# A ring of ten landing buffers instead of six in the expert stage of a decoder trunk, four of them over dead activations

**Trace summary.** How to read it: one execution, slowest core, us unless ns; L and a number is a source line. 1 busy time by engine, 2 the same in 40 slices (tenths; PEclk the granted TensorE clock), 3 DMA queues, 4 the chain that set the end, 5 groups by cost and what they waited for, 6 DMA issues and landing times.

```text
span 1671.8 us, 26628 instructions
## 1 busy us (share of the span) xinstructions
PE 1581.5 (95%) x10040; PEld 1301.4 (78%) x10040; DVE 1058.3 (63%) x1635; ACT 839.1 (50%) x1200; POOL 1.6 (0%) x10
## 2 busy tenths in 40 slices
PE   8999999999999999799998999988999989999995
PEld 7988899999999889688743788634887536888884
DVE  6668666665476767799510899203996107998984
ACT  5236654444442665377400677103775006777772
POOL 0000000000000000000000000000000000000000
PEclk9999999999999999799999999999999999999998
DMA  8423344445443334299799999799997999998980
GB/s 333 152 102 108 120 152 177 176 163 181 161 152 126 113 116 173 82 336 361 287 422 421 413 367 362 321 422 420 383 360 297 421 421 421 362 368 322 350 334 27
DMA packets 62756, 450.68 MB, mean 270 GB/s; under 512 B 6960, under 2 KB 7088, under 8 KB 8624
## 3 DMA queue, kind: packets, MB, share of 16 engines
q1 hardware_dynamic: 62208, 447.84, 69.2%
q10 hardware_dynamic: 432, 1.23, 0.2%
HBM read 447.99 MB, written 1.05 MB: 269 GB/s over the span
## 4 chain that ended last, share of the span: by engine, by line
PE 80%; DMA 12%; DVE 4%; issue 2%; ACT 1%; DVEq 0%; SPq 0%; ACTq 0%
PE pj L1403 15%; PE pj L1405 15%; PE pj L1404 15%; DMA raw<-m_u 9%; PE tp L1403 4%; PE tp L1405 4%; PE tp L1404 4%; PE s L1403 3%; PE s L1405 3%; PE s L1404 3%; PE pj L1806 3%; DMA raw<-m_g 2%; PE s L1806 2%; PE ob L1412 1%; PE ob L1503 1%
## 5 line engine op out<-in xcount | busy, mean ns | idle before, releaser
L1268 DVE TENSOR_TENSOR w_lo<-raw,w_hi 128x1024 fp32r<-128x1024 f32 x415 | 497.9, 1222 | 55.0 <-ACT w_hi L488 48.3
L488 ACT ACTIVATE w_hi<-raw 128x1024 fp32r<-128x1024 f32 x414 | 434.3, 1060 | 134.5 <-PE s L1405 45.8
L1403 PE MATMUL pj<-x_hi,w_hi 128*128 128x272 f32 (+1 forms) x1120 | 332.4, 297 | 2.6 <-DVE x_lo L909 1.2
L1405 PE MATMUL pj<-x_hi,w_lo 128*128 128x272 f32 (+1 forms) x1120 | 323.1, 288 | 0.0
L1404 PE MATMUL pj<-x_lo,w_hi 128*128 128x272 f32 (+1 forms) x1120 | 322.1, 288 | 0.0
L481 ACT ACTIVATE w_hi<-raw 128x1024 fp32r<-128x1024 f32 (+1 forms) x186 | 192.2, 1042 | 164.1 <-PE pj L1405 164.1
L802 DVE TENSOR_TENSOR w_lo<-raw,w_hi 128x1024 fp32r<-128x1024 f32 (+1 forms) x185 | 223.2, 1208 | 31.1 <-ACT w_hi L481 30.0
L1403 PEld LDWEIGHTS pj<-x_hi,w_hi 128*128 128x128 f32 x1120 | 213.0, 190 | 7.5 <-DVE w_lo L802 2.2
L1404 PEld LDWEIGHTS pj<-x_lo,w_hi 128*128 128x128 f32 x1120 | 213.2, 190 | 0.8
L1405 PEld LDWEIGHTS pj<-x_hi,w_lo 128*128 128x128 f32 x1120 | 213.0, 190 | 0.0
L1403 PE MATMUL pj<-w_hi,xg_hi 128*128 128x512 f32 x320 | 129.5, 405 | 14.9 <-DVE xg_lo L1250 6.6
(11 more groups left out here) (297 smaller groups left out, 2352.0 us busy)
## 6 DMA issues: line engine op xcount, KB each, us to landing
raw<-m_g SPq DMA_DIRECT2D x112, 1024.0 KB, 7.5
raw<-m_u SPq DMA_DIRECT2D x112, 1024.0 KB, 7.2
raw<-m_d SPq DMA_DIRECT2D x112, 1024.0 KB, 7.5
raw<-w_in SPq DMA_DIRECT2D x40, 1024.0 KB, 4.8
raw<-f_g SPq DMA_DIRECT2D x11, 1024.0 KB, 4.8
raw<-f_u SPq DMA_DIRECT2D x11, 1024.0 KB, 4.8
raw<-w_out SPq DMA_DIRECT2D x8, 1024.0 KB, 4.8
raw<-f_d SPq DMA_DIRECT2D x8, 1024.0 KB, 4.9
```

Of the source, the lines that this page charges most:

```text
L488: act.activation(ring(w_hi, i, k, c), src, ACT.Copy).then_inc(hi_done, 1)
L1268: dve.tensor_tensor(ring(w_lo, i, k, c), src, ring(w_hi, i, k, c).bitcast(F32), ALU.subtract).then_inc(lo_done, 1)
L1403: pe.matmul(out, l_hi, r_hi, start=first, stop=False)
L1405: return pe.matmul(out, l_lo, r_hi, start=False, stop=last)
```

**Starting point.**

- time, median of 3 runs: 1675.1 us (1674.68 to 1675.81)
- the profiled execution: its own time, its span: 1673.67 us, 1671.8 us
- TensorE (PE) busy: 1581.5 us, 95%
- VectorE (DVE) busy: 1058.3 us, 63%
- ScalarE (ACT) busy: 839.1 us, 50%
- read from HBM: 447.99 MB, 269 GB/s over the span
- chain that ended last: PE 80%, DMA 12%
- `raw<-m_g`, `m_u`, `m_d`: 112 loads each of 1024 KB, 7.5, 7.2 and 7.5 us from issue to landing

**Computes.**

```python
def swiglu(h, wg, wu, wd):
    return (jax.nn.silu(h @ wg) * (h @ wu)) @ wd

def moe_ffn(h, router, wg, wu, wd):
    logits = jnp.einsum('bld,de->ble', h, router).astype(jnp.float32)
    top_v, top_i = lax.top_k(logits, TOP_K)
    w = jax.nn.softmax(top_v, axis=-1)
    comb = jnp.sum(jax.nn.one_hot(top_i, N_EXPERTS, dtype=jnp.float32) * w[..., None], axis=-2)
    y = jnp.zeros_like(h)
    for e in range(N_EXPERTS):          # 8 experts, 1024 -> 3584 -> 1024
        y = y + comb[..., e:e + 1] * swiglu(h, wg[e], wu[e], wd[e])
    return y
```

**Patch.** The ring has ten buffers in the expert stage: the six of `raw` and four in a new tensor `raw2`, placed where `x_hi` and `x_lo` were. The first loads into the four wait until the tokens are turned (`xt_psum` at 4). Piece `at` of the whole stage lands in buffer `at % 10`, so the buffer of a piece is no longer the same in each turn of the loop, and the three turns are written out on all engines. The overflow jobs, a loop at the end that runs only for experts with more tokens than slots, stay on six buffers.

```diff
+RING = NRAW + 4
+BIG_JOBS = [0, 2, 4, 6, 7]
...
+        dense = ExitStack()
+        x_hi_all = sb("x_hi", [P, 2 * KD * T], F32R, scope=dense)
+        x_lo_all = sb("x_lo", [P, 2 * KD * T], F32R, scope=dense)
...
+        dense.close()
         with ExitStack() as moe:
+            raw2 = sb("raw2", [P, RING - NRAW, COLS], scope=moe)
...
-        landed = [sem(f"landed{i}") for i in range(NRAW)]
+        landed = [sem(f"landed{i}") for i in range(RING)]
...
+        def expert_slot(at):
+            i = at % RING
+            return raw[:, i, :] if i < NRAW else raw2[:, i - NRAW, :]
+        def landing(at):
+            return (at // RING + 1 + (MOE0 // NRAW if at % RING < NRAW else 0)) * 16
...
+            def wait_free(at):
+                if at < NRAW:
+                    sp.wait_ge(lo_done, 2 * (MOE0 + at - NRAW + 1))
+                elif at < RING:
+                    sp.wait_ge(xt_psum, 4)
+                else:
+                    J, p = divmod(at - RING, JOB)
+                    if J in BIG_JOBS:
+                        sp.wait_ge(lo_done, 2 * (MOE0 + JOB * BIG_JOBS.index(J) + p + 1))
+                    else:
+                        sp.wait_ge(piece_used, JOB * (J // 2) + p + 1)
+            def job_loads(J, e):
+                for p, (kind, n, half) in enumerate(job_order()):
+                    at = JOB * J + p
+                    wait_free(at)
+                    sp.dma_start(expert_slot(at), expert_source(e, kind, n, half)).then_inc(landed[at % RING], 16)
-            big_loads(0, 0, 0, EARLY)
+            job_loads(0, 0)
             sp.wait_ge(table_ready, 1)
-            with sp.Fori(0, SMALLS) as t:
-                big_loads(t, expert(t * 2), EARLY, JOB)
-                small_loads(t, t, expert(t * 2 + 1))
-                big_loads(t + 1, expert(t * 2 + 2), 0, EARLY, after_small=t)
-            big_loads(SMALLS, expert(2 * SMALLS), EARLY, JOB)
-            big_loads(SMALLS + 1, expert(2 * SMALLS + 1), 0, JOB)
+            for J in range(1, NE):
+                job_loads(J, expert(J))
...
-            with act.Fori(0, SMALLS) as t:
+            for t in range(SMALLS):
                 big(t * 2, t, False, "small")
                 small(t * 2 + 1, t)
...
-            with dve.Fori(0, SMALLS) as t:
+            for t in range(SMALLS):
...
                 def piece():
                     nonlocal q
-                    pe.wait_ge(landed[q % NRAW], uses(J, q))
+                    at = small_at(t, q)
+                    pe.wait_ge(landed[at % RING], landing(at))
                     q += 1
-                    return raw[:, (q - 1) % NRAW, :]
+                    return expert_slot(at)
...
-            with pe.Fori(0, SMALLS) as t:
+            for t in range(SMALLS):
                 big(t * 2, t, "small")
                 small(t * 2 + 1, t)
```

More of the change, by code:

```diff
@@ L67 @@
 JOB_RANK = [0, 1, 4, 2, 5, 3, 6, 7]
-EARLY = NRAW + HI_AHEAD // 2
+RING = NRAW + 4
+BIG_JOBS = [0, 2, 4, 6, 7]
+OVER0 = NE * JOB
 MAX_OVER = 3
@@ L147, in trunk @@
         h = sb("h", [P, KD, T])
[L148 to L151, removed]
         sel = sb("sel", [P, 8], F32R)
@@ L165, in trunk @@
         subg = sb("subg", [P, LAYERS])
+        dense = ExitStack()
+        x_hi_all = sb("x_hi", [P, 2 * KD * T], F32R, scope=dense)
+        x_lo_all = sb("x_lo", [P, 2 * KD * T], F32R, scope=dense)
+        x_hi, x_lo = ([both[:, KD * T * i:KD * T * i + KD * T].rearrange("p (k t) -> p k t", k=KD)
+                       for i in range(2)] for both in (x_hi_all, x_lo_all))
         with ExitStack() as att:
@@ L194, in trunk @@
             ubuf = sb("ubuf", [P, 2, T], scope=ffn)
+        dense.close()
         with ExitStack() as moe:
+            raw2 = sb("raw2", [P, RING - NRAW, COLS], scope=moe)
+            sg = sb("sg", [P, 512], scope=moe)
             xt_hi = sb("xt_hi", [P, 2, D], F32R, scope=moe)
@@ L199, in trunk @@
             xg_lo = sb("xg_lo", [P, D], F32R, scope=moe)
-            sg = sb("sg", [P, 512], scope=moe)
             hb = sb("hb", [P, 512], scope=moe)
@@ L379, in expert_source, with expert_half, over_landing, big_at @@
             return w[bass.ds(e, 1), n, half].rearrange("a p c -> p (a c)")
-        def uses(J, q):
-            return J * (JOB // NRAW * 16) + ((MOE0 + q) // NRAW + 1) * 16
+        def expert_slot(at):
+            i = at % RING
+            return raw[:, i, :] if i < NRAW else raw2[:, i - NRAW, :]
+        def expert_half(at, half):
+            return expert_slot(at)[:, HCOLS * half:HCOLS * half + HCOLS].rearrange("p (k c) -> p k c", k=4)
+        def landing(at):
+            return (at // RING + 1 + (MOE0 // NRAW if at % RING < NRAW else 0)) * 16
+        def over_landing(p):
+            last = (OVER0 - 1 - p % NRAW) // RING * RING + p % NRAW
+            return landing(last) + (p // NRAW + 1) * 16
+        def big_at(b, p):
+            return JOB * BIG_JOBS[b] + p
+        def small_at(t, p):
+            return JOB * (2 * t + 1) + p
         block = ctx.enter_context(nc.Block())
@@ L452, in _ @@
                 with sp.If(o < over):
-                    big_loads(o + BIGS, expert(o + T_OVER), 0, JOB)
+                    e = expert(o + T_OVER)
+                    for p, (kind, n, half) in enumerate(job_order()):
+                        sp.wait_ge(lo_done, o * HJOB + 2 * (MOE0 + JOB * BIGS + max(0, p - NRAW + 1)))
+                        sp.dma_start(raw[:, p % NRAW, :], expert_source(e, kind, n, half))\
+                            .then_inc(landed[p % NRAW], 16)
             for c in range(0, KD, 2):
@@ L481, in split, with split_expert, split_over @@
                 act.activation(ring(w_hi, i, k, c), src, ACT.Copy).then_inc(hi_done, 1)
[L483 to L487, removed]
+            def split_expert(b, i):
+                at = big_at(b, i // 2)
+                act.wait_ge(landed[at % RING], landing(at))
+                if b or i >= NHALF:
+                    act.wait_ge(half_used, b * HJOB + (i - NHALF + 1))
+                act.activation(ring(w_hi, i, 4, 256), expert_half(at, i % 2), ACT.Copy).then_inc(hi_done, 1)
+            def split_over(o, i):
+                p = i // 2
+                act.wait_ge(landed[p % NRAW], o * (JOB // NRAW * 16) + over_landing(p))
+                act.wait_ge(half_used, o * HJOB + (BIGS * HJOB + i - NHALF + 1))
+                src, k, c = half_views(MOE0 + p, i % 2)
                 act.activation(ring(w_hi, i, k, c), src, ACT.Copy).then_inc(hi_done, 1)
@@ L682, in put_part, with big @@
                 act.activation(put_hi[:, :], OB[:, 0:2 * P], ACT.Copy).then_inc(put_hi_done, 1)
-            def big(J, b, ahead, after=None):
+            def big(J, b, ahead, after=None, o=None):
                 q = 0
@@ L691, in used @@
                     for _ in range(count):
-                        if q + HI_AHEAD < HJOB:
-                            split_expert(J, b, q + HI_AHEAD)
+                        if o is not None:
+                            if q + HI_AHEAD < HJOB:
+                                split_over(o, q + HI_AHEAD)
+                        elif q + HI_AHEAD < HJOB:
+                            split_expert(b, q + HI_AHEAD)
                         elif ahead:
-                            split_expert(J + 1, b + 1, q + HI_AHEAD - HJOB)
+                            split_expert(b + 1, q + HI_AHEAD - HJOB)
                         q += 1
@@ L706, in big @@
                     for i in range(HI_AHEAD):
-                        split_expert(J, b, i)
+                        split_over(o, i)
                     xg_part(J)
@@ L765, in small @@
                 for i in range(2):
-                    split_expert(J + 1, t + 1, i)
+                    split_expert(t + 1, i)
                 act.wait_ge(piece_used, t * JOB + JOB)
@@ L784, in _ @@
                 with act.If(o < over):
-                    big(o + NE, o + BIGS, False)
+                    big(o + NE, o + BIGS, False, None, o)
             act.preload_act_table_set("natural_log_exp_and_others")
@@ L1266, in split_expert @@
                 dve.wait_ge(hi_done, b * HJOB + (2 * MOE0 + i + 1))
-                src, k, c = half_views(MOE0 + i // 2, i % 2)
-                dve.tensor_tensor(ring(w_lo, i, k, c), src, ring(w_hi, i, k, c).bitcast(F32),
+                src = expert_half(big_at(b, i // 2), i % 2) if isinstance(b, int) else half_views(MOE0 + i // 2, i % 2)[0]
+                dve.tensor_tensor(ring(w_lo, i, 4, 256), src, ring(w_hi, i, 4, 256).bitcast(F32),
                                   ALU.subtract).then_inc(lo_done, 1)
```

**Forecast.** Big jobs were taken as bound by TensorE, small jobs by their loads. 1675.1 - 29.8 (pieces in hand) - 2 (jumps) + 2 (floor) = 1645.3 us; predicted 1645.5 us, between 1641 and 1656.

**Outcome.** Change in run time: -1.7%.

| | before | after |
|---|---|---|
| time, median | 1674.89 us (4 runs) | 1645.12 us (4 runs) |
| ratio, 95% interval | | 0.9825 [0.9808, 0.9842] |
| span of the profiled execution | 1671.8 us | 1642.8 us |

What follows compares the result with a forecast made beforehand.

Steps and rivals of the forecast that it cites:

- The step of the lead: Each of three small jobs ends 9.9 us earlier with four more pieces landed, at 2.48 us each; 29.8 us altogether.
- The step of the room in the big job: In a big plus small job, loads need 208 of 232 us, leaving 24 us spare to get four pieces ahead.
- The floor of the small job: In small jobs TensorE needs 87.8 us, just below the expected 89.1 us, so 2 us of gain is lost.
- The two jumps: At the turns of the expert loop, writing the loops out takes away two jumps, 1 us gained for each.
- The way to a slower kernel: Fetching written-out code beside the loads stalls engines some 3 us in several places of each job: 1682 us; slower 0.03.

**Why the prediction was right, and the two terms in it that were not.**

**The main cause.** The kernel became 29.8 us faster (1674.89 to 1645.12 us) because the loads enter each of the three small expert jobs with four more pieces landed. A small job eats pieces faster than they arrive (six take 10.5 us of TensorE's time, 7.06 + 3.43, and six landings 14.9 us), so each piece in hand at its start shortens it by the time of one landing. With the loops written out and the ring put back to six buffers the kernel took as long as before (ratio 1.001 [0.9996, 1.0025]), and the small jobs shrank from 100.88 us on average with six buffers to 95.85 with eight and 91.12 with ten.

**The step of the lead: right.** The prediction took a landing as 2.48 us (14.90 us for six pieces in the chain of the kernel before) and four pieces in three jobs as 29.8 us. At the first product of each small job, six pieces had landed with six buffers, eight with eight and ten with ten. Measured between six and ten buffers: 100.88 - 91.12 = 9.76 us in a job, 29.3 us in three. By the Trainium skill, "DMA: Bandwidth & Descriptors", section "Measured", a 16 MB transfer streams at 425 GB/s with a single core reading; the trace agrees for a chain of 1 MB loads kept in flight, at 419 to 422 GB/s.

**The step of the room in the big job: right.** The prediction said that 84 pieces need 208 us of the 232 us that a big and a small job take, so that the lead can be built while TensorE bounds the big job. Measured: in the big job behind the first small one the stream holds 419 to 422 GB/s for 90 us, where with six buffers it had fallen to 363 to 366 GB/s after 30 us, and then drops to 390 GB/s, as a ring that has filled. TensorE is as busy as before meanwhile (30.00 us in each 30 us stretch but the first, which takes in the start of the job: 27.31 us with ten buffers, 28.84 us before).

**The floor of the small job: mis-sized.** The prediction took TensorE's busy time in a small job, 87.8 us, as the time below which no lead helps, and took 2 us off the gain since 89.1 us was so near to it. With half of each piece loaded, so that nothing waits for a landing, a small job took 84.3 to 84.6 us. The busy time of the kernel before contained waiting: the same 633 products have 88.94 us of busy records when they are fed late and 84.19 us when they are not. That it is the lateness, and not the smaller loads, is shown by the kernels with whole loads: with ten buffers TensorE starts each product of the first small job within 0.1 us of its time with half loads for 60 us. So the floor is 6.8 us below the 91.12 us of the changed kernel. Two more buffers gave 5.03 us a job from six to eight and 4.73 us from eight to ten, so the second step is 0.3 us smaller, less than the spread of the jobs of one kernel (0.65 us): no loss to the floor can be made out.

**The two jumps: a term that should have been zero.** The prediction credited 1 us for each of two loop jumps taken away, from an idle time of 2.96 us marked "issue" (the engine waited for nothing that the profile shows) at the first product behind a jump. That idle time is real, but in this place it was worth nothing that the runs could show. In the kernel before, around the jump after the first small job (start us, us, what, idle before it):

```profile
925.94 1.23 DVE L1268 TENSOR_TENSOR w_lo<-raw,w_hi 128x1024 fp32r<-128x1024 f32 x1 [0.50 <-ACT w_hi L488]
...
929.54 0.49 PE L1403 MATMUL pj<-w_hi,xg_hi 128*128 128x512 f32 x1 [2.96 <-issue]
```

The operand was made at 925.94 + 1.23 = 927.17 us and the product began 2.4 us later. The same place in the changed kernel, without a jump:

```profile
914.79 1.22 DVE L1306 TENSOR_TENSOR w_lo<-raw,w_hi 128x1024 fp32r<-128x1024 f32 x1 [0.42 <-ACT w_hi L515]
...
916.16 0.47 PE L1441 MATMUL pj<-w_hi,xg_hi 128*128 128x512 f32 x1 [0.65 <-DVE w_lo L1306]
...
919.40 0.49 PE L1441 MATMUL pj<-w_hi,xg_hi 128*128 128x512 f32 x1 [1.59 <-DVE w_lo L1306]
```

Now the product starts 0.15 us after its operand (914.79 + 1.22 = 916.01), and TensorE then waits for VectorE, 1.59 us here and 0.94 us a little later, which the late start used to cover in part: in the first 25 us of the big job and right before it TensorE is idle for 0.65 + 1.59 + 0.94 = 3.18 us, and before for 2.96 + 0.56 = 3.52 us. The start of a big job goes at the pace of landings (one in 2.48 us) and of VectorE's halves (1.22 us each, two for a piece). So a product that starts earlier there mostly waits longer for the next one. Of the three small jobs the two with a jump gained 2.2 and 2.6 us more than the third and the big jobs behind them lost 2.1 and 1.6 us. Written out with six buffers, the loops brought nothing (ratio 1.001 [0.9996, 1.0025]). The Trainium skill, "Runtime: NRT & Kernel Launch", section "Instruction fetch mechanics", says that a taken branch to code outside the fetched pages stalls until that code arrives. The trace agrees: a fetch of 16 KB on the instruction queue starts at 926.72 us, 0.14 us after TensorE's last product, and the first product behind the jump follows 2.82 us later, at 929.54 (at the second jump 0.13 and 2.88 us). With half of each piece loaded, such a fetch also starts 2.91 us ahead of that product (908.15 and 911.06 us), but TensorE's earlier products last until 0.40 us before it, and those 0.40 us go to an operand. So there the jump was hidden; that the fetch is the one for TensorE's code is inferred from these times.

The two wrong terms, 2 us for the jumps and 2 us against the floor, had opposite signs, so the sum stayed on 1645.3 us. That they cancelled is luck. They are why a total that fits doesn't vouch for its terms.

**The way to a slower kernel, not met.** Written-out code could have stalled the engines on instruction fetches beside a full stream of loads. The two instruction queues moved 1.31 and 0.33 MB after against 1.34 and 0.28 MB before, and with six buffers the written-out kernel was no slower (1673.98 us).

**What stays open.** Loops kept and ten buffers used was not tried, as ten does not divide the 84 pieces of a turn. That the jump is worth nothing is shown with six buffers; with half loads it cost 0.2 to 0.3 us, and for ten buffers it is only argued.

**What to carry to other kernels.**

Where a stage bound by compute and a stage bound by loads alternate, the landing ring is the store that carries bandwidth from the one to the other: each buffer added is worth one landing (here 2.4 to 2.5 us) in each load-bound stage, until the compute-bound stage has no spare bandwidth left or the load-bound one reaches its compute floor. Steps of two were measured, up to ten buffers. Here the floor is 6.8 us off, less than three landings, and the stream is already unbroken for 90 us of a 131 us big job, so I expect both ends to be near; more than ten buffers were not tried. Buffers over tensors that are dead by then cost no space. Don't take an engine's busy time in a stage where it waits often as its floor: feed it less data and measure it. And before an idle time is counted as a gain, look at whether what follows it is waiting for something else that would come no sooner.

**What the runs showed of the hardware.**

TensorE's busy records stretch when its operands land late: the same 633 products were 84.19, 85.95, 87.55 and 88.94 us busy with half loads, with ten, eight and six buffers:

```profile
824.62:916.16 91.54, 85.95 (x633) 46.98 (x633) 10.78 (x21) 10.30 (x22) 0.00 (x0) 1.00 0.98 402
```

```profile
825.97:922.06 96.09, 87.55 (x633) 46.84 (x633) 10.78 (x21) 10.29 (x22) 0.00 (x0) 1.00 0.98 403
```

The first line is the first small job with ten buffers, the second with eight. The granted clock is 1.00, the upper of its two levels (2.4 GHz), in all of them, so the clock isn't the reason. The stream of loads isn't either: it is 402 to 405 GB/s with six, eight and ten buffers alike.

The median from issue to landing of a gate piece was 7.5 us in the kernel before and 6.3, 7.9 and 10.6 us with the loops written out and six, eight and ten buffers, while the stream in the first small job stayed at 402 to 405 GB/s. A longer time to landing was here only more loads waiting in line, no slower transfer.
